# Convolution of the second superchunk on VectorE, per-stage step counts, and no V rows on TensorE in the projection groups of two superchunks

**Profile.** How to read it: one execution, slowest core, us unless ns; L and a number is a source line. 1 busy time by engine, 2 the same in 40 slices (tenths; PEclk the granted TensorE clock), 3 DMA queues, 4 the chain that set the end, 5 groups by cost and what they waited for, 6 DMA issues and landing times. The chain is left out here.

```text
span 3960.9 us, 44181 instructions
## 1 busy us (share of the span) xinstructions
PE 3178.0 (80%) x13904; PEld 2323.4 (59%) x13904; DVE 2942.6 (74%) x7968; ACT 1025.4 (26%) x2553; POOL 2112.7 (53%) x1839
## 2 busy tenths in 40 slices
PE   8984987899989887889988788998888775564565
PEld 8874886677768545767776436776675432221221
DVE  4447546877766799877876998888776997667767
ACT  4412631243331212333412113343311111011111
POOL 0004332555455567665665677766565677545553
PEclk9997998999989899999998899998898897877877
DMA  6668887988889899999999999999999999999997
GB/s 241 212 226 312 324 327 290 343 338 334 308 313 377 332 334 357 383 347 373 386 398 395 338 377 397 386 387 352 341 412 372 315 341 375 422 423 422 424 423 330
DMA packets 316567, 1394.81 MB, mean 352 GB/s; under 512 B 35376, under 2 KB 40880, under 8 KB 251824
## 3 DMA queue, kind: packets, MB, share of 16 engines
q0 software_dynamic: 262656, 1073.86, 70.6%
q1 hardware_dynamic: 52384, 313.43, 20.4%
q10 hardware_dynamic: 1296, 4.72, 0.3%
HBM read 1387.67 MB, written 4.19 MB: 351 GB/s over the span
## 5 line engine op out<-in xcount | busy, mean ns | idle before, releaser
L485 POOL DMA_INDIRECT rowbuf<-eu,idx x800 | 928.8, 1161 | 964.4 <-DVE hdot L1480 496.8
L1480 DVE CUSTOM_DVE_ANT_0 rowbuf<-rowbuf,hb 128x1024 f32<-128x1024 f32 x884 | 1078.0, 1220 | 162.5 <-DMA rowbuf<-eu,idx 86.5
L485 POOL DMA_INDIRECT rowbuf<-ev,idx x800 | 895.5, 1119 | 568.1 <-PE vbank L605 330.5
L605 PE MATMUL vbank<-rowbuf,vdiag 128*128 128x512 f32 x1492 | 778.2, 659 | 342.5 <-ACT vdiag L913 225.8
L525 PE MATMUL main<-xT,ring 128*128 128x256 f32 (+1 forms) x4480 | 807.2, 341 | 56.4 <-ACT mm L957 46.1
L525 PEld LDWEIGHTS main<-xT,ring 128*128 128x128 f32 x4480 | 723.9, 193 | 137.6 <-issue 66.9
L1506 DVE SCALAR_TENSOR_TENSOR acc<-rowbuf,hact,acc 128x1024 f32<-128x1024 f32 x511 | 657.1, 1286 | 107.5 <-DMA rowbuf<-ev,idx 98.8
L605 PEld LDWEIGHTS vbank<-rowbuf,vdiag 128*128 128x128 f32 x1492 | 291.1, 208 | 751.5 <-issue 423.5
L913 ACT ACTIVATE vdiag<-ident,hact 128x128 f32<-128x128 f32 x455 | 162.3, 394 | 434.6 <-DVE hact L1489 396.0
L713 PE MATMUL main<-late,ring 128*128 128x256 f32 (+1 forms) x1280 | 236.8, 348 | 35.7 <-issue 25.2
L713 PEld LDWEIGHTS main<-late,ring 128*128 128x128 f32 x1280 | 211.1, 199 | 60.6 <-issue 28.8
(11 more groups left out here) (223 smaller groups left out, 3431.6 us busy)
## 6 DMA issues: line engine op xcount, KB each, us to landing
ring<-wblocks SPq DMA_DIRECT2D x280, 1024.0 KB, 8.0
rowbuf<-eu,idx POOLq DMA_INDIRECT x800, 8.1
rowbuf<-ev,idx POOLq DMA_INDIRECT x800, 7.6
pw<-poolw SPq DMA_DIRECT2D x20, 256.0 KB, 7.0
h_out<-acc ACTq DMA_DIRECT2D x8, 512.0 KB, 7.6
xT<-xt SPq DMA_DIRECT2D x3, 1024.0 KB, 23.1
zy<-x SPq DMA_DIRECT2D x3, 1024.0 KB, 12.9
craw_ln<-ln1g SPq DMA_DIRECT2D x5, 512.0 KB, 14.8
```

The lines of the kernel that those rows point to most:

```text
L485: pool.indirect_dma_start(rows[r], None, (eu, ev)[table], bass.IndirectOffsetOnAxis(ap=idx[c % 2][:, u, k:k + 1], axis=0)).then_inc(row_re ...
L605: last = pe.matmul(vbank[half][:, :], vdiag[:, n % DIAGS, :], r[:, half * 512:(half + 1) * 512], start=first, stop=False, skip_group_check ...
L1480: last = dve.tensor_tensor_reduce(r, r, hb[c % 2][:, t, :], 1.0, 0.0, ALU.mult, ALU.add, hdot[:, g % 2, k:k + 1])
```

**Starting point.**

- median of 3 runs: 3965.1 us
- the profiled execution: 3962.72 us, its span 3960.9 us
- mean granted TensorE clock: 0.909
- PE busy: 3178.0 us (80%)
- DVE busy: 2942.6 us (74%)
- ACT busy: 1025.4 us (26%)
- POOL busy: 2112.7 us (53%)
- DMA: 1394.81 MB, 352 GB/s over the span

**Computes.**

```python
# per layer (one layer here): x is 1024 tokens x 1024 channels
proj = h @ w_in[i]
pool_in, z, xbc, dt_raw, g_pool, g_ssm = jnp.split(proj, SPLITS, axis=-1)
a_out = pool_mixer(pool_in, pool_w[i], pool_scale[i])
m_out = ssm_mixer(z, xbc, dt_raw, conv_w[i], conv_b[i], dt_bias[i], a_log[i],
                  d_skip[i], ssm_norm_w[i], ssm_out[i])
merged = jax.nn.sigmoid(g_pool) * a_out + jax.nn.sigmoid(g_ssm) * m_out
h = layer_norm(DN_ALPHA * h + merged @ w_out[i], ln1_g[i], ln1_b[i])
h = layer_norm(DN_ALPHA * h + peer(h, w_q[i], sub_keys[i], expert_u[i], expert_v[i]),
               ln2_g[i], ln2_b[i])
...
# in ssm_mixer: a causal depthwise convolution of 4 taps over 4096 channels, then the scan
xbc = jax.nn.silu(causal_depthwise_conv(xbc, conv_w, conv_b))
...
# in peer: 8 heads x 16 experts a token; each expert is one row of U and one of V
h = jnp.einsum('td,thkd->thk', xb, expert_u[ib])
act = (jax.nn.gelu(h.astype(jnp.float32), approximate=False) * gb).astype(xb.dtype)
return jnp.einsum('thk,thkd->td', act, expert_v[ib])
```

**Modification.** The convolution of front 1 is made as that of front 0, on VectorE (`FILL = 2`), at the offsets 9, 12, 15 and 18 of each group, and its pooling is placed from offset 8 instead of 12. Each stage has its own number of steps (`WIDTHS`). The steps by stage were, by even spreading, about 28, 6, 3.5, 9 and 9 in front 1, 100, 22, 12.5, 33 and 33 in front 2, 122, 27, 15, 40 and 40 in front 3, and 128, 28, 16, 42 and 42 in front 4; `WIDTHS` has them after. Fronts 1 and 2 together have 256 steps in both kernels, as do fronts 3 and 4 with 500. The share of V rows on TensorE in the projection groups goes from 0.4 to 0 in fronts 1 and 2.

```diff
--- before.py
+++ after.py
@@ -55,13 +55,32 @@
 WIDE = 10
 TILE = PH * TOPK
 PAIRS = TILES * TILE
-NOMINAL = 256
-SPAN = (146, 56, 200, 244, 256)
-BEGIN = (-122, 24, 80, 280, 524)
+WIDTHS = ((128, 28, 16, 42, 24), (40, 6, 6, 12, 12), (88, 16, 10, 34, 32), (112, 26, 16, 46, 44), (112, 28, 16, 52, 48))
+EARLY = 24
+BEGIN = [EARLY + sum(map(sum, WIDTHS[1:c])) - (0 if c else sum(WIDTHS[0])) for c in range(NC)]
+END = EARLY + sum(map(sum, WIDTHS[1:]))
 PA, PC, PW, PD = 32, 7, 16, 42
 ATC = AJ * PA
 ATW = ATC + 4 * PC
 ATD = ATW + PW
+EDGES = (0, ATC, ATW, ATD, ATD + PD, ATD + 2 * PD)
+
+
+def step(c, off):
+
+    stage = max(n for n in range(5) if EDGES[n] <= max(off, 0))
+    length = EDGES[stage + 1] - EDGES[stage]
+    return BEGIN[c] + sum(WIDTHS[c][:stage]) + (off - EDGES[stage]) * WIDTHS[c][stage] // length
+
+
+def position(p):
+
+    c = max(c for c in range(NC) if BEGIN[c] <= p)
+    at = p - BEGIN[c]
+    for stage, width in enumerate(WIDTHS[c]):
+        if at < width:
+            return c, EDGES[stage] + at * (EDGES[stage + 1] - EDGES[stage]) // width
+        at -= width
 
 
 def step_of_v(q):
@@ -73,6 +92,7 @@
 
 DECAYS = (7, 8, 10, 11)
 CONV = (0, 1, 3, 4)
+FILL = 2
 
 
 def made_main(c, m):
@@ -87,7 +107,7 @@
 def made_turn(c, m):
 
     if m < AJ * TA:
-        return not (c == 0 and m % TA in CONV or CHUNK[c] < NT and m % TA in (6, 9))
+        return not (c < FILL and m % TA in CONV or CHUNK[c] < NT and m % TA in (6, 9))
     return CHUNK[c] == NT or not AJ * TA + 2 <= m < AJ * TA + 4
 
 
@@ -115,10 +135,9 @@
 
 def share_of_pe(p):
 
-    if p >= BEGIN[-1] + SPAN[-1]:
+    if p >= END:
         return 0.6
-    c = max(c for c in range(NC) if BEGIN[c] <= p)
-    off = (p - BEGIN[c]) * NOMINAL / SPAN[c]
+    c, off = position(p)
     if off < ATC:
         return SHARES[c][0] if off % PA >= 19 else 0.0
     if off < ATW:
@@ -128,7 +147,7 @@
     return SHARES[c][2] if off < ATD + 30 else SHARES[c][3]
 
 
-SHARES = ((0.0, 0.0, 0.0, 0.0), (0.4, 0.4, 0.75, 1.0), (0.4, 0.4, 0.75, 1.0), (0.4, 0.4, 0.75, 1.0), (0.4, 0.4, 0.75, 1.0))
+SHARES = ((0.0, 0.0, 0.0, 0.0), (0.0, 0.4, 0.75, 1.0), (0.0, 0.4, 0.75, 1.0), (0.4, 0.4, 0.75, 1.0), (0.4, 0.4, 0.75, 1.0))
 
 
 def assign_rows():
@@ -366,10 +385,6 @@
 
             eng.wait_ge(turn_free, turns(c, m) + BANKS)
 
-        def step(c, off):
-
-            return BEGIN[c] + off * SPAN[c] // NOMINAL
-
         def place(c, x):
 
             return lambda off: step(c, x + off)
@@ -582,7 +597,7 @@
 
             def convolve(c, j, n):
 
-                pe.wait_ge(conv_raw, (c - 1) * 4 * AJ + j * 4 + n + 1)
+                pe.wait_ge(conv_raw, (c - FILL) * 4 * AJ + j * 4 + n + 1)
                 dst_ = turn_bank(c, j * TA, CONV[n])
                 tc = CHUNK[c] * P
                 for ct in range(2):
@@ -625,7 +640,7 @@
                     w = block_in(c, j * (8 // RING), n)
                     dst_ = bank(c, j * MA, n)
                     (tokens if n == 6 else channels)(c, dst_, w, xT).then_inc(block_done, 1)
-                    if n >= 3 and c:
+                    if n >= 3 and c >= FILL:
                         convolve(c, j, n - 3)
                     if n == 4:
 
@@ -643,19 +658,19 @@
                 o = place(c, j * PA)
                 nt = CHUNK[c]
                 until(o(19))
-                if c:
+                if c >= FILL:
                     unturned(pe, c, j * TA + 2)
                 else:
-                    pe.wait_ge(conv_out, j * 4 + 2)
+                    pe.wait_ge(conv_out, (c * AJ + j) * 4 + 2)
                 for t in range(nt):
                     dst_ = turn_bank(c, j * TA, 5 + t)
                     for ct in range(4):
                         last = pe.transpose(dst_[:, ct * P:(ct + 1) * P], xs[:, ct, t * P:(t + 1) * P], ident[:, :])
                     last.then_inc(turn_ready, 1)
-                if c:
+                if c >= FILL:
                     unturned(pe, c, j * TA + 5)
                 else:
-                    pe.wait_ge(conv_out, j * 4 + 4)
+                    pe.wait_ge(conv_out, (c * AJ + j) * 4 + 4)
                 dst_ = turn_bank(c, j * TA, 7)
                 for t in range(nt):
                     for ct in range(2):
@@ -844,8 +859,8 @@
 
                 tc = CHUNK[c] * P
                 dst_ = (xs[:, 0:2, 0:tc], xs[:, 2:4, 0:tc], BT[:, :, 0:tc], CT[:, :, 0:tc])[n]
-                if c == 0:
-                    act.wait_ge(conv_sum, j * 4 + n + 1)
+                if c < FILL:
+                    act.wait_ge(conv_sum, (c * AJ + j) * 4 + n + 1)
                     for ct in range(2):
                         last = act.activation(dst_[:, ct, :], dst_[:, ct, :], ACT.Silu,
                                               bias=cbias[:, ds(j * 8 + n * 2 + ct, 1)])
@@ -1236,13 +1251,15 @@
                 dve.drain()
                 yield
 
-            def convolution(j, n):
-
-                tc = CHUNK[0] * P
+            def convolution(c, j, n):
+
+                tc = CHUNK[c] * P
                 dst_ = (xs[:, 0:2, 0:tc], xs[:, 2:4, 0:tc], BT[:, :, 0:tc], CT[:, :, 0:tc])[n]
-                dve.wait_ge(conv_first, j * 4 + n + 1)
+                dve.wait_ge(conv_first, (c * AJ + j) * 4 + n + 1)
                 if n == 0 and j:
-                    unturned(dve, 0, j * TA - 4)
+                    unturned(dve, c, j * TA - 4)
+                elif n == 0 and c:
+                    unturned(dve, c, 0)
                 for k in range(TAPS):
                     for ct in range(2):
                         w = cw[:, ds(j * 8 + n * 2 + ct, 1), k:k + 1].rearrange("p a b -> p (a b)")
@@ -1624,9 +1641,12 @@
                             for _ in front_dt(0):
                                 pass
                         for n in range(4):
-                            weave(o(11 + n), convolution(j, n), 1)
+                            weave(o(11 + n), convolution(c, j, n), 1)
                     else:
-                        weave(o(12), pooling(c, j, False), 4)
+                        weave(o(8 if c < FILL else 12), pooling(c, j, False), 4)
+                        if c < FILL:
+                            for n in range(4):
+                                weave(o((9, 12, 15, 18)[n]), convolution(c, j, n), 1)
                     until(o(16))
                     weave(o(18), merge_pool(c, j), 1)
                     until(o(20))
```

**Predicted.** PE was taken to bound the groups of fronts 1 and 2, DVE front 3's top-k, with DMA near full. Terms +18 (front 1), −32 (front 2) and −2 (fronts 3 and 4) gave about 16 us less, 3949 us; range 3912 to 3982.

**Outcome.** Slower: a run takes 0.93% more time than it did.

The changed kernel takes a median of 4000.0 us (3992.9 to 4007.1, 8 runs) against 3965.1 us (3957.0 to 3967.5, 8 runs) of the kernel before: a ratio of 1.0093, 95% interval 1.0081 to 1.0105. The forecast was 3949 us.

The account below looks back on a forecast made before the run.

Parts of the forecast that it names:

- the groups give back about the same, since DMA is near full: Fronts 3 and 4: groups losing 10 and 16 steps return about the 36 us that top-k pays; counted as −2 us.
- The prediction's own way to the other side: Fronts 3 and 4: PE's matmuls hold the groups, giving back some 10 us against 36 in top-k; 3975 us; slower had 0.25.
- The price of a step in top-k: Top-k of fronts 3 and 4: each added step costs DVE some 1.4 us, 36 us if DVE stays the limit.
- the forecast sum: Front 1: groups turn from PE-bound to DVE-bound, about 10 us more; six more top-k steps cost 8; together +18 us.
- the rows behind the forecast: Front 1's groups: profile readings of PE busy 187 of 215 us and DVE 139, taken as showing PE the limit.
- the 38 expected: Front 1's groups: PE loses some 29 us of convolution and 9 us of V rows, then needs some 150 us.
- Front 2 was to give back 32 us: Front 2: 27 us from its groups and 5 from its pairs and w_out stage, entered as −32 us.
- where 5 us were forecast: Front 2's pairs and w_out stage: nine steps fewer there were to save 5 us.
- The term of 27 us for the groups: Front 2's groups: 16 V rows leave PE, the limit, 34 us; DVE loses 12 dots, gains some 4 sums; 27 us counted.

**Why the prediction was wrong.**

**The main cause: steps were moved to where they cost time from where they cost hardly any.** The change took 10 and 16 expert steps out of the projection groups of the last two fronts and put 9 and 16 more into their top-k stages. The top-k stages grew from 260 to 277 us and from 268 to 299 us, 48 us together; the groups stayed at 436 and 438 us, and 457 and 455 us. With these step counts alone put back the changed kernel took 3972 instead of 4000 us, and with these step counts alone put into the kernel before it took 3989 instead of 3964 us (what the kernel before took in the same rounds; against it the change costs 36 us). That is 25 to 28 of the 36 us, from both sides. Either edit also moves which late V rows TensorE takes, which by itself was worth 12 to 22 us in other runs, so the whole time alone does not size the cause. The stage lengths do: over the ten kernels of this case, whose late rows are dealt in different ways, the five with the new counts had top-k stages longer by 11 to 18 and by 24 to 33 us than the five with the old ones, and took 35 us more on average for fronts 3 and 4 together.

**The step that failed** is "the groups give back about the same, since DMA is near full": the 26 steps taken out of the groups were to return what the top-k stages paid, some 36 us, with 2 us left over. They returned nothing in the trace, and 1 to 11 us in a front where the number of TensorE's long waits was equal; fronts 3 and 4 together took some 37 us more, where 2 us less were forecast. The DMA share of 0.96, which was read in a top-k stage, was high in the groups too, 0.97, but it did not set their length: with ten steps fewer DMA fell from 374 to 351 GB/s, VectorE's waits for rows from 31 to 16 us, and VectorE's wait for the front's own transposes, made by TensorE and copied by ScalarE, rose from 13 to 40 us (some 9 of these probably go with one more long wait of TensorE, told below). TensorE was busy 398 of 436 us before and 394 of 438 us after. So the front's own chain, and not the rows, set most of the length, and taking rows out gave little. The prediction's own way to the other side, that the groups are held by TensorE's matmuls and give back 10 us while top-k pays 36, was the right one; it was priced at 3975 us, too low because the gains of fronts 1 and 2 were still counted in and because top-k cost 48 us and not 36.

**The price of a step in top-k was right in direction and too low.** It was put at 1.4 us of VectorE. In the two traces 17 us went to 9 steps and 31 us to 16, 1.9 us each; in the runs that moved the late step counts alone it was 1.4 to 2.1 us. The reason given, VectorE's own work, does not hold alone: with 18 V sums moved from VectorE to TensorE both stages kept their length to 2 us, though VectorE worked 11 and 12 us less in them; but TensorE worked 14 us more in each, so that this run does not free VectorE alone. What sets the pace there, gathers, TensorE or VectorE's order, stays open; no run parted them.

**Front 1 came out at the forecast sum, in part by luck; front 2 gave less and for another reason.** Front 1 was to cost 18 us, 10 in its groups and 8 in its top-k, and cost 17: 6 in its groups, 6 in its pairs and w_out, which were not counted, and 5 in its top-k. The direction was right, since VectorE was busy 172 of the 187 us of its groups afterwards and TensorE 154. But the rows behind the forecast were taken from 335 to 550 us, while these groups ran from 371 to 552 us, 181 us with TensorE busy 173 and VectorE 106; TensorE was relieved of 19 us, for the 38 expected. Front 2 was to give back 32 us, 27 in its groups, where 16 V rows left TensorE, and gave back 19. Its groups took 419 instead of 415 us. Those rows sit in the scan part of a group, where by the program TensorE's matmuls wait for VectorE's results; its wait before them grew from 17 to 43 us in these groups when the rows left. With the rows given back the groups took 416 us. Nearly all that front 2 gave back came from its pairs and w_out, which lost 8 of 34 steps and went from 149 to 130 us, where 5 us were forecast; its top-k, with 66 steps in both kernels, went from 242 to 238 us. The term of 27 us for the groups was mis-sized in full.

**A term that was missing: which late rows fall to TensorE.** TensorE stood still 12.5 us for a diagonal weight that ScalarE had in its order behind the square root of the scan's norm. Over all runs one such wait more went with a group stage 3 to 14 us longer, and how many there are hangs on the running sum that deals the V rows to TensorE, which the early shares and step counts shift. With the shares of fronts 1 and 2 at 0.4 again the changed kernel was 15 us faster; with only the late rows dealt as in that run, 7.5 us faster. In the kernel before, a new dealing of the late rows gave 12 us, and in the changed kernel with its late step counts put back it gave 22 us. The Trainium skill, PSUM — Partial Sum Buffer, section "Engine vs sequencer instructions", says that ScalarE's queue is strictly first in, first out. The trace agrees: the diagonal of 0.39 us came only after the square root, whose wait was 16.48 us.

**The account of the 36 us**, going from the kernel before one edit at a time: a better dealing of late rows −12 us (3964 to 3952), convolution on VectorE with the new early step counts −7 (to 3945), no early V rows on TensorE +5 (to 3950), the dealing that comes with it +22 (to 3972), late step counts +28 (to 4000). Each term is a difference of two medians and good to some 5 to 8 us, so the −7 and the +5 are hardly clear of noise, and the +28 holds what the new counts did to the dealing. The terms depend on the order: with the shares at 0.4, the late step counts cost 40 us (3945 to 3985). The convolution on VectorE and the early step counts probably gained a little together; the other parts lost more.

**What to carry to other kernels.**

Read for each stage which chain ends last, and by that price the filler work both where it is taken away and where it is put; a high share of DMA or of an engine does not say that less of it would shorten the stage. Filler rows in a gap of an engine can be free, and moving them to the engine that the gap waits for may gain nothing. Where several in-order engines are scheduled by one running count, a small shift can place a short instruction behind a long wait on another engine; before a difference of half a per cent is put down to an edit, keep the late order fixed and run it again.

**What was not expected of the hardware.**

The granted clock of TensorE fell in the stages where it was relieved: from 0.98 to 0.90 in front 1's groups, where it was busy 173 of 181 us before and 154 of 187 us after, and from 0.96 to 0.92 in front 2's. With the V rows of both back on TensorE it was 0.96 again in front 2's groups and 0.92 in front 1's, whose convolution stayed on VectorE. No run parts what the lower clock costs from what the waits beside it cost.
